# A 7-product scheme for the last quarter of a transformer MLP, and new places for ScalarE and VectorE work

### What is the reference?

```python
def reference(x, ...):
    for l in range(DEPTH):                       # DEPTH = 2
        h = rms_norm(x, norm1_g[l])
        proj = jnp.einsum('bsd,dc->bsc', h, w_in[l])          # 2048 columns: u, v, val, gate
        a_out = spatial_gating(u_a, v_a, ...)                 # gelu, layer norm, 128x128 causal mix
        b_out = conformer_conv(val_b, gate_b, ...)            # gate, depthwise conv of 31, norm, silu
        mix = jnp.concatenate([a_out, b_out], axis=-1)
        x = x + jnp.einsum('bsc,cd->bsd', mix, w_out[l])
        h = rms_norm(x, norm2_g[l])
        f = jnp.square(jax.nn.relu(jnp.einsum('bsd,df->bsf', h, w_ff1[l])))
        x = x + jnp.einsum('bsf,fd->bsd', f, w_ff2[l])
    return rms_norm(x, final_g)
```

### Which lines change?

- `seven` now holds for q = 1, 2 and 3 in steps 2 to 7. The sums of weights for quarter 3 are made in steps 0 and 1, stored, and loaded.
- Inside a seven quarter, `p5` goes ahead of `p4` of the column before, and `p4(3)` and `p3(3)` go in one output column later in the second product.
- The tail of quarter 3 in these steps is new: norm squares, `norm_sum`, `rstd`, `norm_h` and `final_x` for the next step lie in the second product, where before they lay in the first product of `tt` = 1.
- The second norm's first half (`n2`, `tt` = 0) has no `sq_add`: all 8 squares go through TensorE. Its `norm_sum`, `rstd` and `norm_h` come one column earlier.
- Step 0: ScalarE does the squares of `tt` = 1 after the four sigmoids of `tt` = 0 rather than ahead of them; the loads of X for `tt` = 1 wait for the third rather than the fifth weight piece; in steps 0 and 1 three tap builds move behind the second convolution group's evacuation.
- Waits that stood on quarter 2 now stand on quarter 3.

In the diff the old code of the tail stands unchanged behind `else:`, one step deeper, but for the `weight_sum` shown; hunks that only move a wait or pass an argument are cut.

```diff
@@ -37,7 +37,7 @@
 SEVEN = FILLS[:]
 for _q in range(4):
     FILLS += [("w1", _q, 0), ("w1", _q, 1), ("w2", _q, 0), ("w2", _q, 1)]
-    SEVEN += [("w1", _q, 0), ("w1", _q, 1)] + ([("s", _q, 0), ("s", _q, 1)] if _q in (1, 2) else [])
+    SEVEN += [("w1", _q, 0), ("w1", _q, 1)] + ([("s", _q, 0), ("s", _q, 1)] if _q else [])
     SEVEN += [("w2", _q, 0), ("w2", _q, 1)]
 KEPT_NO = {f: k for k, f in enumerate(FILLS)}
 
@@ -49,7 +49,7 @@
 OUT_BANK = (4, 0, 7, 6, 2, 1, 3)
 
 def seven(i, q):
-    return i >= LI and q in (1, 2)
+    return i >= LI and q > 0
 
 
 def fills_of(i):
@@ -253,15 +253,19 @@
     def product(name):
         return (VNf[:, 0:2048], VNf[:, 2048:4096], GPf[:, 0:2048], GPf[:, 2048:4096])[name - 1]
 
-    def part(name, j):
+    Uf32 = U[:].rearrange("p a b -> p (a b)").bitcast(F32)
+
+    def part(name, j, q=0):
+        if name == "rc" and q == 3:
+            return Uf32[:, (j % 2) * 512:(j % 2) * 512 + 512]
         return {"p1": SQ_F32[:, (j % 2) * 512:(j % 2) * 512 + 512], "u2": SIG[:, j % 2, :], "u3": RT[:, j % 2, :],
                 "rc": NSD[:, j % 2, :]}[name]
 
     def f_event(i, q, tt, hc):
         return ("fa" if seven(i, q) and (tt or hc >= 4) else "f", i, q, tt, hc)
 
-    def added(i, n):
-        return n != "n1" or i % LI > 0
+    def added(i, n, tt):
+        return tt == 1 if n == "n2" else n == "nf" or i % LI > 0
 
     NADD = 4
 
@@ -326,7 +330,7 @@
         def norm_sum(i, n, tt, buf):
             b = 6 + tt
             claim(b, "ln", i, n, tt)
-            first = NADD if added(i, n) else 0
+            first = NADD if added(i, n, tt) else 0
             for dc in range(first, 8):
                 if dc == first and first:
                     on.wait_ge("sqadd", i, n, tt, NADD)
@@ -527,9 +531,9 @@
                     weights_in(i, "s", q, 1)
                     weights_in(i, "w1", q, 1)
                 p6(j)
+                p5(j)
                 if j:
                     p4(j - 1)
-                p5(j)
                 p2(j)
                 if j:
                     p3(j - 1)
@@ -539,9 +543,9 @@
             for dco in range(3):
                 claim(held[dco], "xf", i, q, 0, dco)
                 ff2_part(i, q, 0, dco, held[dco], early, True, False)
-                if dco == 0:
+                if dco == 1:
                     p4(3)
-                elif dco == 1:
+                elif dco == 2:
                     p3(3)
             for dco in range(3):
                 ff2_part(i, q, 0, dco, held[dco], late, False, True)
@@ -636,7 +640,7 @@
             wout_whole(i, 0, 7)
             for dco in range(8):
                 wout_whole(i, 1, dco)
-                if dco == 1:
+                if dco == 0:
                     norm_sum(i, "n2", 0, "v")
             for q in range(3):
                 if seven(i, q):
@@ -655,23 +659,37 @@
                     for j in fol[k]:
                         if pre[j][0] == "ss":
                             norm_sum(i + 1, "n1", 0, "u")
+            if seven(i, 3):
+                seven_quarter(i, 3)
+                for dco in range(3, 8):
+                    ff2_mm(i, 3, 0, dco)
+                for dco in range(8):
+                    ff2_mm(i, 3, 1, dco)
+                    if dco == 1:
+                        if last:
+                            norm_sum(i, "nf", 0, "v")
+                        else:
+                            norm_sum(i + 1, "n1", 0, "u")
+                if more:
+                    norm_sum(i + 1, "n1", 1, "u")
+            else:
...
@@ -820,10 +840,7 @@
         def relu(i, q, tt, hc):
             k = (q * 16 + tt * 8 + hc)
             on.wait_ge("ff1", i, q, tt, hc)
-            if seven(i, 2) and q == 3 and tt == 0 and hc < 4:
-                on.wait_ge("fa", i, 2, 1, 7)
-                on.wait_ge("fa", i, 2, 1, 3)
-            elif k >= 4:
+            if k >= 4:
                 p = k - 4
                 on.wait_ge("f", i, p // 16, (p // 8) % 2, p % 8)
             elif k < 2:
...
@@ -863,9 +880,13 @@
                         on.wait_ge("f", i, q, 0, j - 2)
                     elif q == 2:
                         on.wait_ge("f", i, 1, 0, j + 2)
+                    elif q == 3:
+                        on.wait_ge("ss", i, "n2", 1)
+                        if has_more(i):
+                            on.wait_ge("ss", i + 1, "n1", 0)
                     else:
                         on.wait_ge("h", i, "n2", 1, 7)
-                    act.activation(out=part("rc", j), in_=bank(seven_bank.get((i, q), [0] * 6)[3 * (j % 2)]),
+                    act.activation(out=part("rc", j, q), in_=bank(seven_bank.get((i, q), [0] * 6)[3 * (j % 2)]),
                                    func=AF.Relu).then_inc(*C.tick("relu", i, q, 0, j))
                 if j:
                     on.wait_ge("combined", "c12", i, q, j - 1)
@@ -878,8 +899,6 @@
         for dc in range(8):
             square(0, "n1", 0, dc, xs, "u")
         rstd1(0, 0)
-        for dc in range(8):
-            square(0, "n1", 1, dc, xs, "v")
         for i in range(NL):
             more, last = has_more(i), is_last(i)
             carry = expand(carry_of(i))
@@ -887,6 +906,8 @@
             for gi in range(4):
                 tanh(i, 0, gi)
                 if i == 0 and gi == 3:
+                    for dc in range(8):
+                        square(0, "n1", 1, dc, xs, "v")
                     rstd1(0, 1)
                 for k in fol[gi]:
                     what, dc = carry[k]
@@ -950,32 +971,53 @@
                     for dc in range(8):
                         square(i + 1, "n1", 0, dc, ms, "u")
                     rstd(i + 1, "n1", 0, NSD[:, 0, :], ("h", i, "n2", 0, 7))
+            if seven(i, 3):
+                seven_relu(i, 3)
+                for dco in range(8):
+                    if last:
+                        square(i, "nf", 0, dco, xs, "v")
+                    else:
+                        square(i + 1, "n1", 0, dco, xs, "u")
                 if last:
+                    rstdf(i, 0)
                 else:
+                    rstd1(i + 1, 0)
+                for dco in range(8):
+                    if more:
+                        square(i + 1, "n1", 1, dco, ms, "u")
+                    if last:
+                        square(i, "nf", 1, dco, xs, "v")
+                    else:
+                        square(i + 1, "n1", 1, dco, xs, "u")
+                if more:
+                    rstd1(i + 1, 1)
+            else:
...
@@ -989,7 +1031,7 @@
             if n == "n2":
                 on.wait_ge("u", i, 3, tt)
             elif i > 0:
-                on.wait_ge("ff1", i - 1, 3, tt, 7)
+                on.wait_ge(*(("product", "p3", i - 1, 3, 3) if seven(i - 1, 3) else ("ff1", i - 1, 3, tt, 7)))
             if src is ms:
                 on.wait_ge("xm%d" % dc, i, tt)
             ho, ns, xa = H[:, dc, tsl(tt)], NSD[:, tt, :], src(dc, tt)
@@ -997,7 +1039,7 @@
                                      op0=ALU.mult, op1=ALU.mult).then_inc(*C.tick("h", i, n, tt, dc))
 
         def sq_add(i, n, tt, k, buf):
-            if not added(i, n):
+            if not added(i, n, tt):
                 return
             on.wait_ge("sq", i, n, tt, k)
             if k > 1:
...
@@ -1181,12 +1226,12 @@
             on.wait_ge("w%d" % s1, i, ("w1", q, 1))
             if k == 1:
                 on.wait_ge("ss", i, "n2", 0)
-                if q == 2:
-                    on.wait_ge("st0", i, 1)
+                if q >= 2:
+                    on.wait_ge("st0", i, q - 1)
             elif k == 3:
                 on.wait_ge("gout3", i)
-                if q == 2:
-                    on.wait_ge("st1", i, 1)
+                if q >= 2:
+                    on.wait_ge("st1", i, q - 1)
             a11, a12, a21, a22 = half(s0, 0), half(s0, 1), half(s1, 0), half(s1, 1)
             in0, in1, op = ((a21, a22, ALU.add), (product(1), a11, ALU.subtract), (a11, a21, ALU.subtract),
                             (a12, product(2), ALU.subtract))[k - 1]
...
@@ -1286,9 +1331,9 @@
                 if i >= LI:
                     on.wait_ge("tail", i - LI, gi)
             if i > LI:
-                on.wait_ge("product", "p3", i - 1, 2, 3)
+                on.wait_ge("product", "p3", i - 1, 3, 3)
             elif i > 0:
-                on.wait_ge("st1", i - 1, 2)
+                on.wait_ge("st1", i - 1, 3)
             dve.tensor_copy(out=GP[:, :, :, 0:HALO], in_=TAIL[:, l]).then_inc(*C.tick("halo", i))
             carry = expand(carry_of(i))
             fol = following(4, len(carry))
@@ -1321,11 +1366,14 @@
             v_stat(i, 0)
             conv_evac(i, 0)
             if nb == 0:
-                for k in range(15, 20):
+                for k in range(15, 17):
                     taps(i, k)
             v_stat(i, 1)
             conv_red(i, 1)
             conv_evac(i, 1)
+            if nb == 0:
+                for k in range(17, 20):
+                    taps(i, k)
             v_stat(i, 2)
```

(125 more changed lines are left out.)

71 lines of the change are left out of this document (49 added, 22 removed).

### What did one profiled run look like?

The page is one execution under the profiler, slowest core; times in us unless marked ns, Lnnn a source line. Parts: engine busy times, 40 slices in busy tenths (PEclk is TensorE's granted clock), DMA queues, the critical chain, the costliest instruction groups (busy, mean ns, idle before and its releaser), DMA issues.

```text
span 2753.0 us, 38716 instructions; the slowest of 8 cores (2736.7 to 2753.0 us)
## 1 busy us (share of the span) xinstructions
PE 2635.0 (96%) x12837; PEld 1246.6 (45%) x12837; DVE 1537.6 (56%) x2408; ACT 1023.1 (37%) x1681; POOL 131.7 (5%) x220
## 2 busy tenths in 40 slices
PE   5899998999999999999999999999999999999998
PEld 1544445444454444544445444444445444454443
DVE  3664457644656545564456654575555754546545
ACT  2531135312443233533346243362433633245223
POOL 2010000100000000000000000000000000000000
PEclk8999999999999999999999999999999999999999
DMA  7899928999454231343255222342246414234221
GB/s 147 222 214 206 183 33 212 205 221 235 143 179 151 94 121 66 123 149 123 102 190 185 95 103 92 123 153 92 94 157 209 153 62 137 93 108 138 85 85 62
DMA packets 148624, 381.71 MB, mean 139 GB/s; under 512 B 8784, under 2 KB 86736, under 8 KB 117584
## 3 DMA queue, kind: packets, MB, share of 16 engines
q0 software_dynamic: 68320, 209.73, 29.5%
q1 hardware_dynamic: 80112, 169.51, 19.7%
HBM read 328.87 MB, written 96.47 MB: 155 GB/s over the span
## 4 chain that ended last, share of the span: by engine, by line
PE 71%; DVE 9%; ACT 7%; issue 6%; DMA 4%; SPq 1%; DVEq 0%; ACTq 0%; POOL 0%; POOLq 0%
PE ps L555 31%; PE ps L469 18%; PE ps L410 4%; PE ps L450 4%; PE ps L379 3%; PE ps L351 3%; PE ps L346 2%; PE ps L489 2%; DVE H L996 2%; PE ps L389 2%; DVE X L1165 1%; SPq L1505 1%; PE ps L335 1%; ACT NSD L868 1%; DVE SIG L1218 1%
## 5 line engine op out<-in xcount | busy, mean ns | idle before, releaser
L555 PE MATMUL ps<-F,W 128*128 128x512 bf16 x4096 | 897.1, 379 | 2.5 <-DVE F L1175 2.5
L555 PEld LDWEIGHTS ps<-F,W 128*128 128x128 bf16 x4096 | 399.9, 98 | 488.2 <-issue 8.6
L469 PE MATMUL ps<-H,W 128*128 128x512 bf16 x2560 | 564.6, 379 | 16.1 <-DVE H L996 16.1
L1265 DVE TENSOR_TENSOR X<-ps,X 128x512 f32<-128x512 f32 x512 | 351.4, 690 | 403.0 <-PE ps L555 402.8
L469 PEld LDWEIGHTS ps<-H,W 128*128 128x128 bf16 x2560 | 250.1, 98 | 323.3 <-issue 27.7
L833 ACT ACTIVATE SIG<-ps 128x512 f32<-128x512 f32 x160 | 95.4, 596 | 393.8 <-PE ps L469 391.4
L450 PE MATMUL ps<-MIX,W 128*128 128x512 bf16 x1024 | 229.3, 382 | 8.6 <-DMA MIX<-gad 6.5
L1175 DVE TENSOR_TENSOR F<-ps,SIG 128x512 bf16<-128x512 f32 x160 | 110.2, 690 | 142.8 <-ACT SIG L833 142.7
L996 DVE SCALAR_TENSOR_TENSOR H<-X,PV,NSD 128x512 bf16<-128x512 f32 x208 | 149.4, 744 | 43.3 <-ACT NSD L737 43.3
L1175 DVE TENSOR_TENSOR F<-ps,RT 128x512 bf16<-128x512 f32 x160 | 110.4, 690 | 109.5 <-ACT RT L833 109.4
L450 PEld LDWEIGHTS ps<-MIX,W 128*128 128x128 bf16 x1024 | 100.3, 98 | 129.4 <-issue 15.8
(11 more groups left out here) (125 smaller groups left out, 2511.2 us busy)
## 6 DMA issues: line engine op xcount, KB each, us to landing
W<-wbd POOLq DMA_DIRECT2D x132, 1024.0 KB, 7.5
wbd<-W SPq DMA_DIRECT2D x44, 1024.0 KB, 11.4
W<-w_ff POOLq DMA_DIRECT2D x32, 1024.0 KB, 38.6
W<-tapd SPq DMA_DIRECT2D x24, 1024.0 KB, 5.1
W<-ssd POOLq DMA_DIRECT2D x24, 1024.0 KB, 7.2
X<-xT SPq DMA_DIRECT2D x64, 256.0 KB, 8.4
outT<-X SPq DMA_DIRECT2D x16, 1024.0 KB, 5.2
MIX<-xT SPq DMA_DIRECT2D x48, 256.0 KB, 4.6
```

The costliest lines, as they stand in the source:

```text
L469: mm = pe.matmul(bank(b), lhsT=W[:, s, dc, (hc % 4) * 128:(hc % 4 + 1) * 128], rhs=H[:, dc, tsl(tt)], start=(dc == 0), stop=(dc == 7))
L555: mm = pe.matmul(bank(b), lhsT=W[:, s, hc, (dco % 4) * 128:(dco % 4 + 1) * 128], rhs=Fb[:, tt, hc, :], start=first and hc == hcs[0], stop= ...
L1265: dve.tensor_tensor(out=xs(dco, tt), in0=bank(ff2_bank.get((i, q, tt, dco), 0)), in1=xs(dco, tt), op=ALU.add).then_inc(*C.tick("xf", i, q, ...
```

### How long did it take before?

| what | value |
| --- | --- |
| runs, us | 2814.2, 2758.57, 3233.3 (median 2814.2) |
| profiled execution: its time, its span | 2754.17, 2753.0 |
| spans of the 8 cores, us | 2736.7 to 2753.0 |
| mean granted TensorE clock | 0.989 to 0.993 |
| TensorE matmul (PE) busy | 2635.0 us, 96%, 12837 instructions |
| VectorE (DVE) busy | 1537.6 us, 56% |
| ScalarE (ACT) busy | 1023.1 us, 37% |
| chain that ended last, by engine | PE 71%, DVE 9%, ACT 7%, issue 6%, DMA 4% |
| HBM read, written | 328.87 MB, 96.47 MB |

### What was predicted before the run?

TensorE, busy for 96% of the span, was taken to bound the kernel. The terms -21 + 7 - 13 - 13 - 7 + 13 + 3 = -31 us from 2754 gave 2723 us, range 2700 to 2772.

### What happened to the run time?

About level: a run takes 0.23% more time than it did.

The changed kernel takes 1.0023 times what the kernel before takes (95% interval 1.0015 to 1.0031): 6 us more, where 31 us less had been forecast. The times are 2761.57 to 2770.99 us after (median 2767.2), and 2754.92 to 2763.78 us before (median 2758.2). The two profiled executions lie further apart than the ratio says, with spans of 2768.2 and 2753.0 us; what follows accounts for those 15 us.

The account below looks back on a forecast made before the run.

Parts of the forecast that it names:

- Fewer matmuls save 21 us: First products of six quarters (steps 2 to 7): 112 matmuls instead of 128, at 0.22 us each, save 21 us.
- 13 us of waiting for VectorE's sum u3 go: Seven quarters: with p5 and one more output column ahead of p4, 13 of the 15.8 us lost to u3 go.
- Step 0 gains 13 us: First gate's 11.31 us wait and tap builds' 4.09 us: 13 us counted, as part returns at the second half's norm.
- The second norm: 7 us saved, 7 us paid: Eight second norms: four more square matmuls each cost 7 us; the 0.88 us wait for H mostly goes, about 7 us.
- VectorE ends 4 us late at a change of layer, 13 us: Layer 0 to layer 1, three times: VectorE ends some 4 us late, the next projection waits for H, 13 us.
- The tails into a new block cost 3 us, and the extra traffic finds idle DMA: Step 1's and 3's tails: 8 norm multiplies ahead of the gates cost 3 us; weight sums (2 MB a step) cost nothing.
- The strongest rival: Late VectorE queue at step ends costs 8 us each in steps 2 to 7; sums' stores hold back steps 0, 1: 2770 us.

Follow-up runs that it names:

- reorderings alone: The kernel before with all other parts of the change, without the seven-product quarter 3 and its new tail: 2748.08 and 2747.54 us, ratio 0.996.
- fewer additions: The changed kernel, but VectorE no longer adds up first squares in the first norm's second half (all eight go through TensorE): ratio to the kernel before 1.0016.

### Why was the prediction wrong?

The forecast was 31 us less; it came out 6 us more. The main cause: the change moves the final norm's multiplies of a block's first half from quarter 3's first product into its second, so the stores of that half and, behind them in SyncE's fixed order, the loads of the convolution's tap matrices go out later (at step 4 the first of four at 1409.7 rather than 1394.1 us). They and the next block's loads of X then keep the DMA engines at 95% while the gated tiles go to DRAM and back, and TensorE waits 11.93 and 9.45 us for them at steps 4 and 6, where it had waited 1.97 and 2.49. With the tap loads alone put ahead of those stores, the waits were 2.44 and 2.37 us and the ratio to the kernel before fell from 1.0023 to 0.9974. With the X loads put behind the trip of the gated tiles (the spread) it was 0.994. The kernel before, with nothing but the stores held back (longer than the change does, and at three transitions rather than two), took 31 us more.

The Trainium skill (DMA: Bandwidth & Descriptors, section Issuing engines are not separate DMA queues) says that transfers started by different engines run on the same 16 DMA engines and interleave. No run here shows it for different engines, since SyncE alone issued the tap loads, the X loads and the trip of the gated tiles. What the trace shows is a store of 256 KB, issued beside the tap and X loads, whose load back could be issued only 15.2 us after it at a DMA share of 0.95 and 272 GB/s, and 6.6 us after it before, at a share of 0.81 and 249 GB/s.

The steps of the prediction, one by one:

- **Fewer matmuls save 21 us.** Too large. In step 2 quarter 3 took 56.79 us before and 54.40 after, without the wait behind it: 2.4 us and not 3.5. That the rest went into small waits of the seven-product quarter is likely, but was not shown. Six times this is 14 us.
- **13 us of waiting for VectorE's sum u3 go.** Wrong: the named wait went (15.8 to 0.3 us), but a seven-product quarter went only from 53.4 to 53.2 us, 2.4 us in twelve. With the two products swapped, TensorE waits for another sum (u2, 5.5 us) and in gaps too short to be named. This reads as one chain between TensorE, ScalarE and VectorE in which the order only moved the wait; no run took that chain apart.
- **Step 0 gains 13 us.** Wrong: the first column mean, behind all of this, came at 85.66 us before and 85.54 after. TensorE's wait ahead of the first gate, 11.31 us, went down to 2.0, but the squares that had caused it now run later, and H of the second half was ready at 57.8 us in both. The wait was slack: another chain ended at the same time. The wait of 4.09 us that the tap builds caused did go (to 0.69, and 1.01 one place on), but the gather of the convolution's output then waited 6.1 us where it had waited 2.9.
- **The second norm: 7 us saved, 7 us paid.** Better: in step 2 the way from the column mean to the end of quarter 0's first product went from 101.79 to 100.94 us, 0.85 us less with the four extra matmuls in it, about 7 us over eight steps, where the forecast had nothing.
- **VectorE ends 4 us late at a change of layer, 13 us.** Right: 3.51 us of waiting three times, and 1.7 us for slower matmuls behind two of them, 14 us in all. The wait is for the last addition to X rather than for H, and the clock's part was not foreseen. With four VectorE additions taken away there, the waits fell to 1.70, 1.71 and 2.06 us.
- **The tails into a new block cost 3 us, and the extra traffic finds idle DMA.** This is the step that failed. It priced the eight norm multiplies on VectorE and the 2 MB of sums. It did not ask what waits on the moved final multiplies. The sums are not in the crowd, and the prediction's "step 1's and 3's tails" are those of steps 3 and 5, since step 1 has no seven-product quarter. In place of the 3 us the two transitions cost 24: by the rows, 17 us more waiting for the spread (11.93 + 9.45 against 1.97 + 2.49), 4 us for the slower clock behind it, and some 3 us at the step's start.

With 2 us more at the final norm, and 1 us less of waiting at step 2, these terms come to about 16 us; the profiled spans differ by 15.2. The strongest rival that the prediction named (8 us in each of steps 2 to 7 for late VectorE work, and steps 0 and 1 held back by the stores of the sums) gave nearly the right time, 2770 us, by luck: at step 4 the gates kept pace with TensorE (the last multiply started at 1437.6 us, the product ahead of the convolution ended at 1438.4), steps 0 and 1, where the sums are stored, got 3.5 us shorter, and most of the loss lies in two places and not in six.

The edge of quarter 3 itself stays thin. The reorderings alone took 10 us off the kernel before, and the full change with the X loads out of the way 2 to 4 us more than that edit took off the kernel before. At a change of layer quarter 3 costs: from the first column mean of step 2, 4 or 6 to that of the next step it took 329.6, 329.3 and 329.3 us with the reorderings alone and 332.2, 331.9 and 330.3 with quarter 3, since its product saves 2.4 us and the wait behind its tail takes 3.5, or 5.2 with the slower clock. That quarter 3 pays at all in this form was not shown.

### What carries over to other kernels?

When a piece of compute moves, look up which transfers wait on it, and then what stands behind those in the same in-order queue: here tap loads that needed nothing from the moved multiplies were held by 15 us. Bulk transfers that have time to spare belong behind a small round trip that TensorE is about to need: the X loads moved there were issued from 1437.4 us and first used at 1493.7. And a named wait is worth its full length only if no second chain ends at the same place: 9 us of waiting went from the first gate, and the time of step 0 stayed.

### What did the runs show of the hardware?

A wait of a few microseconds can cost half as much again. The changed kernel's TensorE idled 3.51 us at the start of step 3, and busy time in stretches (us; PE, PEld, DVE, ACT, POOL busy; granted clock, DMA share, GB/s) shows the lower clock level (1.2 of 2.4 GHz) behind it:

```profile
1070.90:1074.30 3.40, 0.00 (x0) 0.00 (x0) 3.40 (x7) 0.71 (x2) 0.00 (x0) 1.00 0.27 72
1074.40:1077.70 3.30, 3.30 (x9) 1.30 (x10) 1.15 (x3) 0.45 (x1) 0.00 (x0) 0.53 0.60 246
1080.40:1084.00 3.60, 3.60 (x18) 1.64 (x17) 0.69 (x1) 3.47 (x5) 0.00 (x0) 1.00 0.00 0
```

Nine matmuls in 3.3 us, then 18 in 3.6. The second run of this product's matmuls begins 6.00 us after the first, and 4.31 us at full clock, so the price was 1.7 us. It does not follow every time: at the start of step 7 the same kernel idled 3.51 us and its next eight matmuls took 1.89 us, as at full clock.

```profile
2424.93 1.89 PE L350 MATMUL ps<-H,W 128*128 128x512 bf16 x8 [3.51 <-DVE X L1310]
```

Over the eight cores of the changed kernel's profiled execution there are 24 such waits of 3.51 or 3.52 us: 20 had the slower matmuls behind them, and 4 had not. In the kernel with fewer additions, after 24 waits of 1.70 to 2.06 us, none had.

TensorE's wait for the gated tiles to come back from DRAM gives a wider range, over the eight cores in six profiled executions: the kernel before, the changed one, and the experiments with the reorderings alone, the X loads or the tap loads moved in the changed kernel, and fewer additions. From the first matmul behind the wait to the next column mean it is 5.67 us at full clock. Behind 42 waits of 0.38 to 2.02 us it was that every time; behind 48 waits of 2.04 to 4.45 us it was longer in 28, mostly 7.33 us; behind 32 waits of 5.77 to 11.93 us it was 6.95 to 8.54 us every time. So between 2.04 and 4.45 us the length of the wait alone does not tell: one of 2.04 us had the slower matmuls behind it, and one of 3.76 us had them too, but one of 3.67 us had not.
